# A recurrent layer's 16 channel tiles: four groups with seams, or one pipeline

## The edit

The groups remain as buffers only. The 16 tiles become 16 steps: a step does a tile's gate and block gates, then the input projections that a table gives (`INPUTS_AT`), then the output of the tile five before. The order of slabs follows, PSUM banks 4 to 6 are dealt out in turn to block gates and inputs, and ScalarE and VectorE follow the same steps. The square roots stay one per group, now right after the group's fourth tile.

```diff
+INPUTS_AT = {0: (4,), 1: (5,), 2: (6,), 3: (7, 8), 4: (9, 10), 5: (11,), 6: (12,), 7: (13,), 8: (14,), 9: (15,)}
+STEPS = 4 * GROUPS
+BEHIND = 5
+def output_at(n):
+    return n - BEHIND if BEHIND <= n < STEPS - 1 else None
...
+def odd_tiles():
+    tiles = [(7 if n == 0 else 3 + n, "u", n, 0) for n in range(4)]
+    k = 0
+    for n in range(STEPS):
+        tiles.append((7, "gate", n, 0))
+        for tile in [("lru", n, q) for q in range(4)] + [("u", m, 0) for m in INPUTS_AT.get(n, ())]:
+            tiles.append((4 + k % 3,) + tile)
+            k += 1
     return tiles
...
 # ScalarE
-                for g in range(GROUPS):
-                    for r in range(4):
-                        output_gate(g, r)
-                        gates(g, r)
-                        if r:
-                            decay(g, r - 1)
-                        split(odd(o_gate(g) + r + LEAD))
-                        if g and r > 1:
-                            tau(g, r - 2)
-                    decay(g, 3)
-                    if g < LAST:
-                        tap(g + 1, 0)
-                    for r in range(2 if g else 0, 4):
-                        tau(g, r)
-                    if g < LAST:
-                        tap(g + 1, 1)
-                    roots(g)
-                    if g < LAST:
-                        tap(g + 1, 2)
-                        tap(g + 1, 3)
+                for n in range(STEPS):
+                    g, r = n // 4, n % 4
+                    output_gate(g, r)
+                    gates(g, r)
+                    split(ring("gate", n).at(LEAD))
+                    decay(g, r)
+                    for m in INPUTS_AT.get(n, ()):
+                        tap(m // 4, m % 4)
+                    tau(g, r)
+                    if r == 3:
+                        roots(g)
...
 # VectorE
-                for g in range(GROUPS):
-                    for r in range(4):
-                        gated(g, r)
...
-                        driven(g, r)
-                        split(odd(o_gate(g) + r + LEAD))
-                    if g < LAST:
-                        conv(g + 1, 0)
...
+                for n in range(STEPS):
+                    g, r = n // 4, n % 4
+                    gated(g, r)
                     if g:
+                        weighed(g - 1, r)
+                    driven(g, r)
+                    split(ring("gate", n).at(LEAD))
+                    if g:
+                        scans(g - 1, r)
+                    for m in INPUTS_AT.get(n, ()):
+                        conv(m // 4, m % 4)
...
 # TensorE
-                for g in range(GROUPS):
-                    for r in range(4):
-                        gates(4 * g + r)
-                        if g and r == 1:
-                            output(4 * g - 4)
-                    for r in range(4):
-                        if g < LAST:
-                            inputs(4 * g + 4 + r)
-                        if g and r < 3:
-                            output(4 * g - 3 + r)
-                for r in range(4):
-                    output(4 * LAST + r)
+                for n in range(STEPS):
+                    gates(n)
+                    for m in INPUTS_AT.get(n, ()):
+                        inputs(m)
+                    if output_at(n) is not None:
+                        output(output_at(n))
+                for n in range(STEPS - 1 - BEHIND, STEPS):
+                    output(n)
```

More of the change, by code:

```diff
@@ L65 @@
 LAST = GROUPS - 1
[L68 to L73, removed]
 O_SLABS = 56
@@ L79 @@
 O_RING = O_SLABS - WHOLE_SLABS
-def whole_order():
[L84 to L90, removed]
-def odd_source():
-    ring = [0] * O_RING
-    for g in range(GROUPS):
-        for r in range(4):
[L98 to L101, removed]
@@ L104, in input_tiles @@
[L104 to L111, removed]
-    return tiles
-ODD_TILES = input_tiles(0)
-for _g in range(GROUPS):
-    ODD_TILES += gate_tiles(_g) + (input_tiles(_g + 1) if _g < LAST else [])
+INPUTS_AT = {0: (4,), 1: (5,), 2: (6,), 3: (7, 8), 4: (9, 10), 5: (11,), 6: (12,), 7: (13,), 8: (14,), 9: (15,)}
@@ new lines, with ring_order @@
+STEPS = 4 * GROUPS
+BEHIND = 5
+def output_at(n):
+    return n - BEHIND if BEHIND <= n < STEPS - 1 else None
+def ring_order():
+    order = [("u", n) for n in range(4)]
+    for n in range(STEPS):
+        order += [("gate", n)] + [("u", m) for m in INPUTS_AT.get(n, ())]
+    return order
+def whole_order():
+    order = []
+    for n in range(STEPS):
+        if n % 2 == 0:
+            order.append(("lru", n // 2))
+        if output_at(n) is not None:
+            order.append(("out", output_at(n)))
+    return order + [("out", n) for n in range(STEPS - 1 - BEHIND, STEPS)]
@@ new lines @@
+RING_ORDER, WHOLES = ring_order(), whole_order()
+def odd_source():
+    place = {}
+    for n in range(STEPS):
+        g, r = n // 4, n % 4
+        place["u", n] = (0, 10, 20, 34)[g] + r
+        place["gate", n] = (4, 14, 28, 38)[g] + 3 * (r // 2) + r % 2
+        place["out", n] = (24, 44, 48, 52)[g] + r
+        place["lru", n // 2] = (4, 14, 28, 38)[g] + 3 * (r // 2) + 2
+    return [place[s] for s in RING_ORDER], [place[s] for s in WHOLES]
+def odd_tiles():
[6 more added lines that the diff above has]
+            k += 1
+    return tiles
@@ L120, in odd_place @@
+ODD_TILES = odd_tiles()
 def odd_place(kind, n, q=0):
@@ L370, in program, with ring @@
         RING_SOURCE, WHOLE_SOURCE = odd_source()
+        def ring(kind, n):
+            return odd(RING_ORDER.index((kind, n)))
         def odd_bank(kind, n, q=0):
@@ L827, in tap @@
                     n = 4 * g + r
-                    s = odd(o_u(g) + r)
+                    s = ring("u", n)
                     split(s.at(LEAD))
@@ L851, in output_gate @@
                     n = 4 * g + r
-                    s = odd(o_gate(g) + r)
+                    s = ring("gate", n)
                     act.wait_ge(w_used, s.n + 1)
@@ L1384, in conv @@
                     n = 4 * g + r
-                    split(odd(o_u(g) + r + LEAD))
+                    split(ring("u", n).at(LEAD))
                     dve.wait_ge(tap_done, n + 1)
@@ L1433, in odd_layer @@
                     conv(0, r)
-                for g in range(GROUPS):
-                    for r in range(4):
-                        gated(g, r)
-                        if g and r == 0:
-                            weighed(g - 1, 1)
-                        if g and r == 1:
[L1440 to L1444, removed]
-                        driven(g, r)
-                        split(odd(o_gate(g) + r + LEAD))
-                    if g < LAST:
-                        conv(g + 1, 0)
-                    if g:
-                        weighed(g - 1, 3)
-                        scans(g - 1, 3)
-                    if g < LAST:
[L1453 to L1457, removed]
+                for n in range(STEPS):
+                    g, r = n // 4, n % 4
+                    gated(g, r)
+                    if g:
+                        weighed(g - 1, r)
[5 more added lines that the diff above has]
+                        conv(m // 4, m % 4)
                 for r in range(4):
@@ L1740, in gates @@
                 def gates(n):
-                    from_z(odd(o_gate(n // 4) + n % 4), tile("gate", n, 0, T2), None, T2, XO)
+                    from_z(ring("gate", n), tile("gate", n, 0, T2), None, T2, XO)
                     w = whole("lru", n // 2)
@@ L1749, in inputs @@
                 def inputs(n):
-                    from_z(odd(o_u(n // 4) + n % 4), tile("u", n), 1 if n == 0 else None, T1)
+                    from_z(ring("u", n), tile("u", n), 1 if n == 0 else None, T1)
                 for n in range(4):
                     inputs(n)
-                for g in range(GROUPS):
-                    for r in range(4):
-                        gates(4 * g + r)
-                        if g and r == 1:
-                            output(4 * g - 4)
-                    for r in range(4):
-                        if g < LAST:
-                            inputs(4 * g + 4 + r)
-                        if g and r < 3:
-                            output(4 * g - 3 + r)
-                for r in range(4):
-                    output(4 * LAST + r)
+                for n in range(STEPS):
+                    gates(n)
+                    for m in INPUTS_AT.get(n, ()):
+                        inputs(m)
+                    if output_at(n) is not None:
+                        output(output_at(n))
+                for n in range(STEPS - 1 - BEHIND, STEPS):
+                    output(n)
             def enter(base, e, banks, columns=False):
```

## What the kernel has to compute

```python
def odd_layer(z, w_in, conv_w, conv_b, w_a, b_a, w_x, b_x, lam, w_out):
    zp = jnp.einsum('btd,de->bte', z, w_in)
    u, gate = split_cols(zp, ODD_SPLITS)            # 2048 + 2048
    up = jnp.pad(u, ((0, 0), (CONV_PAD_LEFT, CONV_PAD_RIGHT), (0, 0)))
    xc = conv_b
    for tap in range(CONV_WIDTH):                   # 4
        xc = xc + up[:, tap:tap + T] * conv_w[tap]
    y = (lru_direction(xc, ..., reverse=False) + lru_direction(xc, ..., reverse=True))
    y = y * jax.nn.silu(gate)
    return jnp.einsum('bte,ed->btd', y, w_out)

def lru_direction(xc, w_a, b_a, w_x, b_x, lam, reverse):
    r = jax.nn.sigmoid(blocks(xc, w_a) + b_a)       # 16 blocks of 128 x 128
    i = jax.nn.sigmoid(blocks(xc, w_x) + b_x)
    log_a = -LRU_C * r * jax.nn.softplus(-lam)
    a = jnp.exp(log_a)
    b = jnp.sqrt(-jnp.expm1(2.0 * log_a)) * i * xc
    # h = a_t * h + b_t over the tokens
```

## The kernel as it stood

| | |
|---|---|
| median of 3 runs | 1657.2 us |
| the profiled execution: time, span | 1656.57 us, 1654.7 us |
| TensorE busy | 1588.9 us, 96% |
| VectorE busy | 1128.6 us, 68% |
| ScalarE busy | 889.5 us, 54% |
| mean granted TensorE clock | 0.985 |
| the layer's block gates (line 1746), first and last start | 347.1 and 497.9 us |
| the layer's output matmuls (line 1734), first and last start | 395.7 and 525.4 us |

### Its profile

How to read it: one execution, slowest core, us unless ns; L and a number is a source line. 1 busy time by engine, 2 the same in 40 slices (tenths; PEclk the granted TensorE clock), 3 DMA queues, 4 the chain that set the end, 5 groups by cost and what they waited for, 6 DMA issues and landing times.

```text
span 1654.7 us, 32152 instructions
## 1 busy us (share of the span) xinstructions
PE 1588.9 (96%) x12436; PEld 1538.9 (93%) x12436; DVE 1128.6 (68%) x1711; ACT 889.5 (54%) x1407; POOL 52.6 (3%) x68
## 2 busy tenths in 40 slices
PE   7989999997999999999999999999999999999996
PEld 7977889997998999999999999999999899999996
DVE  4875677466778666687768655686567777776666
ACT  5644565376665544466555544464445755464443
POOL 0000000000001000003000000000000030000000
PEclk9989999898999999999999999999999999999998
DMA  5433123543443655545444655555554444655553
GB/s 197 133 102 99 65 77 108 186 140 117 163 167 115 206 184 181 189 140 173 149 161 153 206 190 190 184 172 191 190 185 157 155 153 139 198 166 188 186 181 136
DMA packets 73314, 263.66 MB, mean 159 GB/s; under 512 B 8144, under 2 KB 9680, under 8 KB 73104
## 3 DMA queue, kind: packets, MB, share of 16 engines
q1 hardware_dynamic: 69408, 248.46, 45.9%
q0 software_dynamic: 3824, 14.05, 2.5%
HBM read 261.43 MB, written 1.05 MB: 159 GB/s over the span
## 4 chain that ended last, share of the span: by engine, by line
PE 85%; DVE 8%; ACT 4%; DMA 2%; issue 2%; DVEq 0%; SPq 0%; ACTq 0%
PE PS L1494 24%; PE PS L1496 23%; PE PS L1495 23%; PE PS L1734 3%; DVE w_lo L938 2%; PE PS L1746 2%; PE PS L1848 1%; DMA raw<-stream 1%; PE PS L1680 1%; ACT w_hi L501 1%; PE PS L1505 1%; DVE zf L1263 1%; PE PS L1670 1%; PE PS L1656 1%; PE PS L1659 1%
## 5 line engine op out<-in xcount | busy, mean ns | idle before, releaser
L1494 PE MATMUL PS<-YH,w_hi 128*128 128x256 f32 (+1 forms) x2748 | 795.1, 289 | 10.9 <-DVE YL L956 3.2
L1496 PE MATMUL PS<-YH,w_lo 128*128 128x256 f32 (+1 forms) x2748 | 779.1, 284 | 0.0
L1495 PE MATMUL PS<-YL,w_hi 128*128 128x256 f32 (+1 forms) x2748 | 778.9, 283 | 0.0
L938 DVE TENSOR_TENSOR w_lo<-raw,w_hi 128x1024 fp32r<-128x1024 f32 x468 | 574.7, 1231 | 152.2 <-ACT w_hi L501 148.8
L501 ACT ACTIVATE w_hi<-raw 128x1024 fp32r<-128x1024 f32 x468 | 490.9, 1052 | 98.0 <-PE PS L1496 48.4
L1494 PEld LDWEIGHTS PS<-YH,w_hi 128*128 128x128 f32 x2748 | 521.3, 190 | 17.6 <-issue 10.8
L1495 PEld LDWEIGHTS PS<-YL,w_hi 128*128 128x128 f32 x2748 | 520.9, 190 | 2.8 <-issue 0.5
L1496 PEld LDWEIGHTS PS<-YH,w_lo 128*128 128x128 f32 x2748 | 522.4, 190 | 0.0
L1494 PE MATMUL PS<-hH,w_hi 128*128 128x256 f32 x832 | 233.0, 280 | 6.4 <-DVE hL L1031 6.4
L1495 PE MATMUL PS<-hL,w_hi 128*128 128x256 f32 x832 | 233.0, 280 | 0.0
L1496 PE MATMUL PS<-hH,w_lo 128*128 128x256 f32 x832 | 232.9, 280 | 0.0
(11 more groups left out here) (294 smaller groups left out, 1422.0 us busy)
## 6 DMA issues: line engine op xcount, KB each, us to landing
raw<-stream SPq DMA_DIRECT2D x468, 512.0 KB, 4.0
work<-stream POOLq DMA_DIRECT2D x24, 512.0 KB, 4.7
X<-x SPq DMA_DIRECT2D x1, 1088.0 KB, 4.9
out<-zf SPq DMA_DIRECT2D x8, 128.0 KB, 2.0
work<-rope SPq DMA_DIRECT2D x1, 544.0 KB, 7.8
work<-levels POOLq DMA_DIRECT2D x1, 512.0 KB, 4.2
work<-inv_count POOLq DMA_DIRECT2D x1, 512.0 KB, 5.5
work<-band POOLq DMA_DIRECT2D x1, 408.0 KB, 4.4
```

Of the source, the lines that this page charges most:

```text
L938: dve.tensor_tensor(w_lo[:, s.slot, :], raw[:, s.slot % RAW, :], f32(w_hi[:, s.slot, :]), ALU.subtract).then_inc(lo_ready, 1)
L1494: pe.matmul(to, wh, xh, start=start, stop=False, skip_group_check=True)
L1495: pe.matmul(to, wh, xl, start=False, stop=False, skip_group_check=True)
L1496: return pe.matmul(to, wl, xh, start=False, stop=stop, skip_group_check=True)
```

## Expected

TensorE was taken as the limit in the recurrent layer, so only idle time and clock could change. The terms, -11.1 + 3 + 1 + 1 + 0.5 = -5.6 us, led to 1651.5 us, range 1646.5 to 1657.

## Measured

The kernel needs nearly the same time, 0.38% less.

The kernel takes 1650.1 us after the change (median of 6 runs, 1647.8 to 1651.7) against 1656.3 us before on the same occasions: ratio 0.9962, 95% interval 0.9950 to 0.9974, so 6.2 us faster (4.3 to 8.3). The profiled execution after has a span of 1647.7 us.

What follows compares the result with a forecast made beforehand.

Steps and rivals of the forecast that it cites:

- The seam goes: Before tile 4's block gates: inputs convolved long before use remove 8.4 us of waiting and 2.7 at low clock, 11.1 us.
- A stall of 3 us at tile 4, from the square root: Square roots and table loads, about 5 us, delay ScalarE's emptying of block gates; one projection covers this, 3 us lost.
- About 1 us at tile 12: The square roots after a group's fourth tile stall tile 12 too, where no input is left: about 1 us lost.
- About 1 us for two convolutions in step 4: Step 4 carries two convolutions, which may cost 1 us on VectorE.
- About 0.5 us more idle at the end: ScalarE's chain behind the last gates is about 3 us shorter, but two output tiles, not three, cover it: 0.5 lost.
- The fear that ScalarE and VectorE would fall behind in every step: TensorE loses about 1 us in each of 16 steps, clock drops at tile 4: about 1665 us; chance of slower 0.11.

## Looking back

### Why the forecast was right in size, and where its steps missed

The forecast was 1651.5 us, 5.7 us faster, and the change brought 6.2 us. The main cause is the first seam, between channel tiles 3 and 4. Before, TensorE stood idle 8.4 us there for two convolutions and then lost some 2.6 us at the lower clock (six block gates took 3.09 us, where eight take 1.83 otherwise; the mean clock was 0.56 from 387 to 393 us). What made those convolutions late was the order on two other engines: a square root with its table load (3.3 us) stood between ScalarE's taps, and the weighing and scan of tile 0 (3.8 us) ahead of VectorE's last convolution. With nothing but this order turned at the first seam of the old kernel, it took 1650.3 us, 4.6 us below before, and the layer 190.7 us; the whole pipeline gave 191.1 us, from 196.2. Counted from the layer's first matmul, the last of the four convolutions began 5.8 us sooner in that run (after 49.99 us, not 55.79) and the one ahead of it 2.0 us sooner (47.25, not 49.28). By these times about 2.0 us of the 5.8 are the wait behind the square root and 3.8 the weighing and scan; the two orders were not turned one by one.

**The seam goes: right. Because the inputs are spread: wrong.** The forecast put the 11.1 us at the seam down to convolutions made long before their use. With the pipeline kept but each group's four inputs projected in a row again, the kernel took 1649.0 us, 5.8 us below before, so spreading them brought nothing that shows. The rows that the forecast rested on gave who ended the wait (a convolution), but not what that convolution itself had been waiting behind. ScalarE's and VectorE's timelines had it, and so had the chain from which those rows were taken: the table load of the square root at 373.43 us, the weighing and scan from 380.53 us.

**A stall of 3 us at tile 4, from the square root: right in idle time, too small in cost.** TensorE idled 2.97 us there, and without the square roots the stall was gone. The forecast reckoned about 5 us for four square roots and two table loads, which are those of the last group; the first three groups take one of 2.02 us, 4.6 us with both loads (378.75 to 383.38). What the sum lacked was the clock, which fell behind the stall to a mean of 0.71 over 5.8 us. The 15 matmuls from 384.19 to 387.97 us took 3.8 us; at the full clock's 0.23 us for a block gate and 0.126 for a projection matmul they take 2.1. So some 1.7 us more, which the sum left out.

**About 1 us at tile 12: too small.** It was 1.46 us of idle, and the eight block gates around it took 0.3 us more than their usual 1.83 (3.56 us from the first to the next matmul, idle time included), at a clock of 1.00.

**About 1 us for two convolutions in step 4: not there.** After the change tile 5 waits for nothing. The term is real only when the stall at tile 4 is gone: without the square roots, 0.64 us of idle showed up there, for one of these convolutions.

**About 0.5 us more idle at the end: right.** It was 1.88 us (0.63 and 1.25) before and 2.46 us (1.56 and 0.90) after. ScalarE's and VectorE's way from the last block gates to the first output of the last group shrank from 12.5 to 9.6 us, but 7 us of outputs cover it instead of 10.4.

**Not in the forecast:** three sets of eight block gates in the old kernel took 2.08 to 2.10 us, against 1.83 us otherwise, because they waited a little for ScalarE; after the change none does, 0.8 us. So the errors nearly cancel: 2.4 us too little for tiles 4 and 12 and 0.1 at the end, and 1.8 us in the other direction from the step 4 term and these waits. That makes -4.9 us for the layer, where its length shrank by 5.0 us. That the forecast came within 0.5 us of the whole is thus luck in part: errors of opposite sign cancelled, and the gain of the layer alone was 5.0 us. The fear that ScalarE and VectorE would fall behind in every step, and the time rise to 1665 us, did not come true: from 390 to 459 us, which takes in five steps with block gates, an input and an output each, TensorE was busy all 69.0 us.

A way in which this could have gone wrong did show in a run: with the square root put behind the last tap, and the weighing and scan behind the last convolution, at all three seams of the old kernel, it took 1662.7 us, 8.0 us above before. At the second and third seam outputs run between the inputs, ScalarE waits 4.96 us for each projection, and the square root that had used this wait came 8 us later, so that TensorE idled 6.2 us at these two seams and the clock fell behind the stalls (means of 0.69 over 11 us and 0.72 over 9 us).

The Trainium skill (ScalarE: Activation LUTs, section What ACT_TABLE_LOAD costs) gives about 1.28 us for a table load and 1.38 us more for a drain, 2.66 us for each switch. The trace agrees on the load, 1.28 us every time, but shows no drain: after the change the Tanh ends at 378.74, the load begins at 378.75 and the square root at 380.05 us. The measurement decides: a switch cost 1.3 us of ScalarE's time here.

### What to carry to other kernels

When the trace says that an engine waits for another, look one step further back: what stood ahead of the late instruction in its own engine's order. A long operation with a function table switch belongs where its engine waits anyway, and that place differs from seam to seam, so an order that is best at one seam can cost more than it saved at the next. Before rewriting a stage as a pipeline, turn the two or three instructions at its worst wait; here that gave as much within the intervals, 4.6 us against 6.2.

### What was not expected of the hardware

The clock did not follow the length of the stall alone. With the inputs spread, 2.97 us of idle at tile 4, after 30.9 us of unbroken work, was followed by a mean clock of 0.71 over 5.8 us, so by 1.2 GHz (0.50) for more than half of it and 2.4 GHz (1.00) for the rest. With each group's four inputs projected in a row, 2.91 us of idle at the same place, after 28.6 busy of 29.0 us, was followed by the full clock. The windows at the stall and behind it, of the kernel with the inputs in a row:

```profile
375.00:382.30 7.30, 4.39 (x33) 3.80 (x31) 2.75 (x5) 7.00 (x9) 0.00 (x0) 1.00 0.39 126
382.30:388.10 5.80, 5.68 (x35) 4.66 (x35) 5.56 (x10) 5.66 (x12) 0.00 (x0) 1.00 0.20 60
```

So some 1.7 us hung on the clock behind one stall, in one profiled execution of each kernel. It is not the same in every run: over a whole run the mean granted clock was 0.988 in three of the seven runs with the inputs in a row (1647.1 to 1648.0 us, the profiled one among them) and 0.986 in the other four (1649.0 to 1653.8 us). Where in those four the clock was low is not on record.

Nor did it take one long stall. In the old kernel with the order turned at the first seam, idle times of 0.69 and 1.95 us came with a mean clock of 0.78 from 377.0 to 384.6 us, and the six block gates behind the second took 2.90 us, where at full clock eight take 1.83.
